# One diffusion layer on eight cores: the third block's rows loaded ahead of half a weight chunk, and its first norm placed two units sooner

## The chip, the cores and the metric

The kernel runs on the eight cores of one Trainium2 chip. Each core works on its own tokens with the same weights, and no core waits for another. The metric is the device time of the slowest core in microseconds. Each core has TensorE (matrix products into PSUM), VectorE, ScalarE and GpSimd (elementwise work), SyncE (issue of transfers) and 16 DMA engines that move data between HBM and SBUF.

## The reference

One layer of a hybrid backbone, cut here to what the change touches: the first norm and modulation, and the input projection that reads them.

```python
def trunk_layer(x, cond, lp, layer_idx, rope, k_ctx, v_ctx):
    shift1, scale1, gate1, shift2, scale2, gate2 = ada_modulation(cond, w_ada, b_ada)
    h = rmsnorm(x, n1) * (1 + scale1) + shift1
    proj = h @ w_in
    xf, q, k, v = jnp.split(proj, [D_FOURIER, D_FOURIER + D_QK, D_FOURIER + 2 * D_QK], axis=-1)
    q = rmsnorm(q.reshape(B, S, N_DIFF_HEADS, 2, DIFF_HEAD_DIM), qg)   # k likewise
    if rope is not None:
        q = apply_axial_rope(q, *rope)                                 # k likewise
    ...
    o = rmsnorm(diff_attention(q, k_all, v_all, lam), subg) * (1.0 - lam_init)
    x = x + gate1 * (jnp.concatenate([fourier_mix(xf), o], axis=-1) @ w_out)
    h2 = rmsnorm(x, n2) * (1 + scale2) + shift2
    return x + gate2 * conv_glu(h2, w_gate, w_up, conv_w, conv_b, w_down), k, v
```

D_MODEL is 1024, D_FOURIER 256, D_QK and D_ATTN 768. Each core takes one sample of 1024 tokens (rope, cached context) and two prompts of 256 tokens (no rope).

## The kernel before

Tokens stand along the free dimension, features along the partitions. A core's 1536 tokens are three blocks of 512: blocks 0 and 1 are the sample, block 2 the two prompts. x[b] holds a block as eight chunks k of 128 features, in f32; hT holds the normalised and modulated input in bf16. The program of each engine is an instruction stream of its own, written out by hand, in order; engines wait for each other by semaphores alone.

The first norm goes over the blocks in the order n1_blocks = (2, 0, 1), so the third block to be normed is block 1, x[1]. For each block ScalarE squares the rows in four quarters of two chunks (square_x, L880), TensorE sums the squares over the features with a matrix of ones (sumsq1, L477), ScalarE makes the reciprocal root by logarithm and exponential (rstd_of, L884 and L886), and VectorE multiplies quarter by quarter (norm1, L1114). For the first two blocks ScalarE and VectorE then share the modulation into hT; for the third VectorE does all eight chunks itself, two behind each quarter (h_on_dve, L1124).

The input projection is 42 units. A unit is one slice m of 128 output columns for one block: eight matmuls over k (project, L510). The list order names them: units 0 to 15 take m = 2, 3, 0, 1, 4, 5, 6, 7, each for block 2 and then block 0. Units 4 to 7 are so the Fourier input, m = 0 and 1, whose results are only copied out (L920). Units 0 to 3 and 8 to 15 are queries. A query or key unit u has a tail: square on ScalarE (L925), a mean square on TensorE at the next step (mean_square, L519), logarithm and exponential on ScalarE (L932, L934), the normalisation on VectorE (normalised, L1160). If its block is of the sample, as in units 1, 3, 9, 11, 13 and 15, then come a cast and a product with the cosine on GpSimd (L1412, L1417), a rotation on TensorE at step u + 3 (rotate, L526), and product and sum on VectorE (roped, L1171 and L1174). Unit 16 is the first that reads block 1's hT. Value rows (values, L610 and L612) come in from step 16 on.

All engines walk through the same steps t. At a step TensorE runs project(t), then the sums of squares whose entry in sq1_at is the step before, the mean square of unit t - 1 and the rotation of unit t - 3. ScalarE runs the copy or square of unit t, the root of unit t - 1, and then the squares that sq1_at gives to this step and the root that rstd1_at gives to it. VectorE runs roped(t - 3), normalised(t - 1), and then what xn1_at gives to the step: (2, 0, 1) is the first quarter of the third block. Four PSUM banks serve the projection: unit u waits until the result of unit u - 4 is read.

The projection's weights lie in HBM in f32 as five groups of 512 columns (m // 4) and are cast on their way to bf16. Groups 0 and 1 come in halves of 256 columns: d_win[0] for columns 256 to 511 of group 0 (m = 2, 3), d_win0b for its columns 0 to 255 (m = 0, 1), d_win[1] and d_win1b for the halves of group 1. GpSimd issues these, the blocks 0 and 1 of x and the first modulation weights in one go at the start of the program, and so they stand in one queue. A half group is 0.5 MB, a quarter of a block 0.5 MB as well. SyncE issues block 2 and small tables; a table for the Fourier part waits for the third block's second product (xn_ok, L1509).

Of the kernel before, what the change touches and what calls it, by code (L numbers as in the profile page):

```python
# [24 lines left out]
def build_nc():  # L25
    nc = bass.Bass("TRN2", target_bir_lowering=False)

    def din(name, shape, dt=F32):
        return nc.dram_tensor(name, list(shape), dt, kind="ExternalInput").ap()
# [11 lines left out]
    w_in = din("w_in", [5, 128, 8, 512])  # L41
# [15 lines left out]
    with es:  # L57
# [3 lines left out]
        def sem(name):  # L61
            return es.enter_context(nc.semaphore(name))
# [25 lines left out]
        def carve(off, shape, dt=F32):  # L88
            n = 1
            for s_ in shape[1:]:  # L90
                n *= s_
            if dt == F32:
                assert off + 4 * n <= ARENA_BYTES
                ap = arena[:, off // 4: off // 4 + n]
            else:
                assert off + 2 * n <= ARENA_BYTES
                ap = arena[:, off // 4: off // 4 + n // 2].bitcast(BF16)
            if len(shape) == 3:
                ap = ap.rearrange("p (a b) -> p a b", a=shape[1])
            elif len(shape) == 4:  # L100
                ap = ap.rearrange("p (a b c) -> p a b c", a=shape[1], b=shape[2])
            return ap
# [24 lines left out]
        win_slots = [carve(o_, [128, 8, 512], BF16) for o_ in (R0 + 61728, R0 + 69920, R0 + 78112, 0, 8192)]  # L127
# [64 lines left out]
        d_win0b, d_win1b = sem("d_win0b"), sem("d_win1b")  # L192
# [83 lines left out]

            return (0, 1, 6)[i]

        sq1_at = [(2, 0, 5), (2, 1, 6), (2, 2, 7), (2, 3, 7)]
        rstd1_at = {8: 2}  # L280
        xn1_at = {8: (2, 0, 1), 9: (2, 1, 2), 10: (2, 2, 3), 11: (2, 3, 4)}


        T_UH, T_U, T_POS, T_PR = 18, 19, (24, 26), 28
# [1094 lines left out]
        def pool_program(h):  # L1379
# [8 lines left out]
                h.dma_start(out=wa0[4 + qq], in_=w_ada[qq]).then_inc(d_wa0[4 + qq], 16)  # L1388
            h.dma_start(out=win_slots[0][:, :, 256:512], in_=w_in[0][:, :, 256:512]).then_inc(d_win[0], 16)
            h.dma_start(out=ropeT, in_=c_rope).then_inc(d_rope, 16)  # L1390
            h.dma_start(out=win_slots[0][:, :, 0:256], in_=w_in[0][:, :, 0:256]).then_inc(d_win0b, 16)
            for q in range(4):
                h.dma_start(out=x[1][:, 2 * q:2 * q + 2, :], in_=xT[:, 1, 2 * q:2 * q + 2, :]).then_inc(d_x[1][q], 16)
            h.dma_start(out=win_slots[1][:, :, 0:256], in_=w_in[1][:, :, 0:256]).then_inc(d_win[1], 16)
            h.dma_start(out=win_slots[1][:, :, 256:512], in_=w_in[1][:, :, 256:512]).then_inc(d_win1b, 16)
            h.wait_ge(h_d, h_count(h_dve, 1, 7))
# [143 lines left out]

        sp_program(nc.sync)
        pool_program(nc.gpsimd)
        pe_program(nc.tensor)
        act_program(nc.scalar)
# [114 lines left out]
```

## Time and profile before

| | us |
|---|---|
| three runs | 765.54, 768.44, 782.89 |
| median | 768.44 |
| the profiled execution, its own time | 766.26 |
| its span, first to last instruction of the slowest core | 765.2 |
| spans of the cores 0 to 7 | 765.2, 761.3, 761.0, 762.1, 760.6, 760.0, 765.2, 762.2 |
| TensorE busy with matmuls on core 0 | 691.3 |
| VectorE, ScalarE, GpSimd busy on core 0 | 382.6, 357.0, 128.5 |

All times in rows are counted from the first instruction of the core. Matmuls are pipelined and their ends are modelled: a unit's row of 1.89 us overlaps with the next one by 0.16.

### The profile page before, as it was taken

To read this page: it belongs to the slowest core of one execution; us is meant where nothing else is said; L and a number is where in the kernel's file an instruction comes from. 1 tells how busy PE (TensorE), PEld (TensorE's weight loads), DVE (VectorE), ACT (ScalarE), POOL (GpSimd) and SP (SyncE) were. 2 spreads that over 40 slices of the span, in tenths; PEclk is the share of its full clock that TensorE was granted. 3 is DMA by queue.
4 is the path that set the end of the run, shared out by engine and by line. 5 is a ranking of instruction groups with operands and counts; after the bars stand their busy time and mean duration, and the time that the engine had idled before them with its cause. 6 is when DMAs were issued, how large, how long until landed. Compare 5 with 4: busy or idle time off the path is not lost.

```text
span 765.2 us, 13221 instructions; the slowest of 8 cores (760.0 to 765.2 us)
## 1 busy us (share of the span) xinstructions
PE 691.3 (90%) x4522; PEld 343.6 (45%) x4522; DVE 382.6 (50%) x682; ACT 357.0 (47%) x466; POOL 128.5 (17%) x178
## 2 busy tenths in 40 slices
PE   1339799999798998999799999999999999999998
PEld 0124354454465665555444444444444444444443
DVE  0342836566357767444676755555555555211111
ACT  2327546556888899888825533333233333000000
POOL 6001225356222213010013001110011000000000
PEclk9859999999989999999999999999999999999999
DMA  8999813812595619600009903322333122311111
GB/s 236 158 203 211 171 44 60 202 48 92 88 157 93 111 27 177 128 3 1 1 2 159 158 1 55 51 38 52 55 56 56 34 43 39 82 66 55 53 59 55
DMA packets 29600, 64.64 MB, mean 84 GB/s; under 512 B 5344, under 2 KB 12896, under 8 KB 28384
## 3 DMA queue, kind: packets, MB, share of 16 engines
q0 software_dynamic: 20640, 50.34, 37.2%
q1 hardware_dynamic: 8896, 13.46, 5.2%
q8 instruction: 39, 0.64, 0.4%
q14 instruction: 25, 0.20, 0.1%
HBM read 93.15 MB, written 9.44 MB: 134 GB/s over the span
## 4 chain that ended last, share of the span: by engine, by line
PE 75%; DVE 9%; DMA 5%; issue 5%; ACT 4%; POOL 1%; DVEq 0%; another core or an unknown queue 0%; ACTq 0%; POOLq 0%
PE ps_all L864 15%; PE ps_all L815 14%; PE ps_all L826 14%; PE ps_all L510 8%; PE ps_all L728 7%; DMA arena<-w_ada 5%; PE ps_all L707 4%; PE ps_all L612 3%; ACT arena L1018 2%; PE ps_all L775 2%; PE ps_all L668 2%; DVE arena L1290 2%; PE ps_all L610 1%; DVE arena L1238 1%; PE ps_all L519 1%
## 5 line engine op out<-in xcount | busy, mean ns | idle before, releaser
L1018 ACT ACTIVATE arena<-ps_all 128x1024 bf16<-128x1024 f32 x156 | 151.2, 1026 | 20.1 <-PE ps_all L708 19.5
L864 PE MATMUL ps_all<-arena 128*128 128x512 bf16 x528 | 114.1, 379 | 0.0
L826 PE MATMUL ps_all<-arena 128*128 128x512 bf16 x504 | 112.4, 379 | 0.8 <-DVE arena L1361 0.8
L815 PE MATMUL ps_all<-arena 128*128 128x512 bf16 x504 | 112.4, 379 | 0.7 <-DVE arena L1303 0.7
L728 PE MATMUL ps_all<-arena 128*128 128x129 bf16 x1248 | 97.3, 223 | 2.7 <-issue 1.4
L728 PEld LDWEIGHTS ps_all<-arena 128*128 128x128 bf16 x1248 | 72.2, 98 | 35.3 <-issue 34.5
L510 PE MATMUL ps_all<-arena 128*128 128x512 bf16 x336 | 82.6, 391 | 5.1 <-DVE arena L1124 3.8
L864 PEld LDWEIGHTS ps_all<-arena 128*128 128x128 bf16 x528 | 51.6, 98 | 62.4 <-issue 0.3
L826 PEld LDWEIGHTS ps_all<-arena 128*128 128x128 bf16 x504 | 49.3, 98 | 60.5 <-issue 1.2
L815 PEld LDWEIGHTS ps_all<-arena 128*128 128x128 bf16 x504 | 49.3, 98 | 60.4 <-issue 1.2
L1071 ACT ACTIVATE arena<-arena 128x1536 f32<-128x1536 f32 (+1 forms) x22 | 31.3, 1424 | 84.4 <-DVE arena L1364 75.6
L707 PE MATMUL ps_all<-arena 64*128 64x512 bf16 (+1 forms) x168 | 60.9, 374 | 6.8 <-ACT arena L1018 5.6
L1375 DVE SCALAR_TENSOR_TENSOR arena<-ps_all,mods,arena 128x512 f32<-128x512 f32 x24 | 18.0, 751 | 93.6 <-PE ps_all L864 93.6
L708 PE MATMUL ps_all<-arena 64*128 64x512 bf16 (+1 forms) x168 | 61.4, 377 | 0.0
L1368 DVE TENSOR_TENSOR arena<-arena,ps_all 128x512 bf16<-128x512 f32 x63 | 39.6, 683 | 37.2 <-ACT arena L1071 37.2
L1357 DVE SCALAR_TENSOR_TENSOR arena<-ps_all,vec,arena 128x1023 f32<-128x1023 f32 x22 | 28.2, 1282 | 58.6 <-ACT arena L1068 55.9
L510 PEld LDWEIGHTS ps_all<-arena 128*128 128x128 bf16 x336 | 33.2, 100 | 46.1 <-issue 11.8
L1063 ACT ACTIVATE arena<-ps_all,vec 128x1024 f32<-128x1024 f32 x22 | 26.5, 1203 | 48.5 <-PE ps_all L815 48.5
L1160 DVE SCALAR_TENSOR_TENSOR arena<-ps_all,vec,arena 128x512 f32<-128x512 f32 (+1 forms) x36 | 26.9, 748 | 29.0 <-ACT arena L934 27.5
L1481 POOL DMA_DIRECT2D arena<-w_gate x19 | 10.4, 547 | 161.8 <-PE ps_all L826 153.4
L925 ACT ACTIVATE arena<-ps_all 128x512 bf16<-128x512 f32 x36 | 21.5, 597 | 33.6 <-PE ps_all L510 33.1
L1475 POOL TENSOR_TENSOR arena<-arena 128x512 f32<-128x512 f32 x18 | 19.0, 1056 | 106.2 <-DVE arena L1238 106.2
(155 smaller groups left out, 802.0 us busy)
## 6 DMA issues: line engine op xcount, KB each, us to landing
arena<-w_ada POOLq DMA_DIRECT2D x24, 512.0 KB, 8.2
arena<-xT POOLq DMA_DIRECT2D x3, 2048.0 KB, 12.3
yT<-arena SPq DMA_DIRECT2D x24, 256.0 KB, 2.1
arena<-w_gate POOLq DMA_DIRECT2D x22, 256.0 KB, 3.9
arena<-w_up POOLq DMA_DIRECT2D x22, 256.0 KB, 4.6
arena<-w_down POOLq DMA_DIRECT2D x8, 704.0 KB, 7.9
arena<-xT POOLq DMA_DIRECT2D x8, 512.0 KB, 34.6
arena<-w_in POOLq DMA_DIRECT2D x3, 1024.0 KB, 36.9
```

Of the source, the lines that this page charges most:

```text
L510: ins = h.matmul(bank(pj_banks[u % 4]), win_slots[g][:, k, mc * 128:(mc + 1) * 128], hT[:, k, b * 512:(b + 1) * 512], start=(k == 0), stop ...
L707: h.matmul(bank(pr[0], n, c0), kt[0:64, :], q[0:64, :], start=True, stop=True)
L708: ins = h.matmul(bank(pr[1], n, c0), kt[64:128, :], q[64:128, :], start=True, stop=True)
L728: ins = h.matmul(o_region(r), E[:, r // 4, qb * 128:(qb + 1) * 128], v_tile(g, ti, qb), start=first and r % 3 == 0, stop=last, skip_group_ ...
L815: ins = h.matmul(bank(ffn_bank(f, b)), wg(f)[:, k, :], hT[:, k, b * 512:(b + 1) * 512], start=(k == 0), stop=(k == 7))
L826: ins = h.matmul(bank(ffn_bank(f, 3 + b)), wu(f)[:, k, :], hT[:, k, b * 512:(b + 1) * 512], start=(k == 0), stop=(k == 7))
L864: ins = h.matmul(bank(down_bank(j)), wd[d_][:, f, :], uT[:, f, b * 512:(b + 1) * 512], start=(f == 0), stop=(f == NFC - 1))
L1018: h.activation(out=E.rearrange("p c n -> p (c n)"), in_=ps_all[:, pr[0] * 512: pr[0] * 512 + 1024], func=AF.Exp, scale=0.125).then_inc(e_o ...
L1071: h.activation(out=t1[:, 0:cols], in_=t1[:, 0:cols], func=AF.Silu).then_inc(si_ok, 1)
L1160: h.scalar_tensor_tensor(out=dst, in0=src_, scalar=gcol, in1=ln_r[v % 2], op0=ALU.mult, op1=ALU.mult).then_inc(qn_ok, 1)
L1357: h.scalar_tensor_tensor(out=t1[:, 1:1024], in0=gs[:, 0:1023], scalar=w0, in1=t1[:, 1:1024], op0=ALU.mult, op1=ALU.add).then_inc(cv_ok, 1)
L1368: h.tensor_tensor(out=uT[:, f, b * 512:(b + 1) * 512], in0=t1[:, b * 512:(b + 1) * 512], in1=bank(ffn_bank(f, 3 + b)), op=ALU.mult).then_i ...
```

## The change

The four issues of the third block's quarters move ahead of the issue of group 0's columns 0 to 255, in the same queue. The squares of the third block move from steps 5, 6, 7, 7 to 4, 4, 5, 5, and with them the sums on TensorE one step behind each; its root from step 8 to 6; its four products with their modulations from steps 8 to 11 to steps 6 to 9. The number of instructions and of bytes stays as it was.

```diff
@@ -276,9 +276,9 @@
-        sq1_at = [(2, 0, 5), (2, 1, 6), (2, 2, 7), (2, 3, 7)]
-        rstd1_at = {8: 2}
-        xn1_at = {8: (2, 0, 1), 9: (2, 1, 2), 10: (2, 2, 3), 11: (2, 3, 4)}
+        sq1_at = [(2, 0, 4), (2, 1, 4), (2, 2, 5), (2, 3, 5)]
+        rstd1_at = {6: 2}
+        xn1_at = {6: (2, 0, 1), 7: (2, 1, 2), 8: (2, 2, 3), 9: (2, 3, 4)}
@@ -1388,9 +1388,9 @@
             h.dma_start(out=ropeT, in_=c_rope).then_inc(d_rope, 16)
-            h.dma_start(out=win_slots[0][:, :, 0:256], in_=w_in[0][:, :, 0:256]).then_inc(d_win0b, 16)
             for q in range(4):
                 h.dma_start(out=x[1][:, 2 * q:2 * q + 2, :], in_=xT[:, 1, 2 * q:2 * q + 2, :]).then_inc(d_x[1][q], 16)
+            h.dma_start(out=win_slots[0][:, :, 0:256], in_=w_in[0][:, :, 0:256]).then_inc(d_win0b, 16)
             h.dma_start(out=win_slots[1][:, :, 0:256], in_=w_in[1][:, :, 0:256]).then_inc(d_win[1], 16)
```

## Rows read from the trace of the kernel before

**Rows 1.** The chain that ended last, on core 0, by engine: share of the span.
```profile
PE 75%; DVE 9%; DMA 5%; issue 5%; ACT 4%; POOL 1%; DVEq 0%; another core or an unknown queue 0%; ACTq 0%; POOLq 0%
```

**Rows 2.** Issues by source line, core 0: ns of issue, first to last start; issue to landing.
```profile
L1390 POOL DMA_DIRECT2D arena<-c_rope x1: 550/550/550, 8.9 to 8.9; - x1
...
DMA to landing us min/median/max: 47.7/47.7/47.7
...
L1391 POOL DMA_DIRECT2D arena<-w_in x1: 891/891/891, 9.4 to 9.4; - x1
...
DMA to landing us min/median/max: 51.8/51.8/51.8
...
L1393 POOL DMA_DIRECT2D arena<-xT x4: 547/550/553, 10.3 to 11.8; - x4
...
DMA to landing us min/median/max: 52.6/54.3/56.2
...
L1394 POOL DMA_DIRECT2D arena<-w_in x1: 896/896/896, 12.4 to 12.4; - x1
...
DMA to landing us min/median/max: 59.5/59.5/59.5
```

**Rows 3.** Timeline, TensorE of core 0, units 0 to 8: start, length, what [idle before].
```profile
52.11 5.97 PE L510 MATMUL ps_all<-arena 128*128 128x512 bf16 x16 [3.79 <-DVE arena L1124]
...
62.02 1.89 PE L510 MATMUL ps_all<-arena 128*128 128x512 bf16 x8
...
72.14 1.89 PE L510 MATMUL ps_all<-arena 128*128 128x512 bf16 x8 [1.32 <-DMA arena<-w_in]
```

**Rows 4.** Timeline, TensorE of core 0, rotations of units 9 and 11, units 15, 16.
```profile
84.27 0.38 PE L526 MATMUL ps_all<-arena,cbf 128*128 128x512 bf16 x1 [1.61 <-POOL arena L1412]
84.64 1.89 PE L510 MATMUL ps_all<-arena 128*128 128x512 bf16 x8
...
91.72 0.59 PE L526 MATMUL ps_all<-arena,cbf 128*128 128x512 bf16 x1 [3.04 <-POOL arena L1412]
92.10 3.06 PE L510 MATMUL ps_all<-arena 128*128 128x512 bf16 x8
...
95.22 1.89 PE L510 MATMUL ps_all<-arena 128*128 128x512 bf16 x8
```

**Rows 5.** Core 6: units 4 and 16 on TensorE; landings of the third block's quarters.
```profile
63.28 1.89 PE L510 MATMUL ps_all<-arena 128*128 128x512 bf16 x8
...
96.40 2.77 PE L510 MATMUL ps_all<-arena 128*128 128x512 bf16 x8
...
DMA to landing us min/median/max: 53.8/55.1/56.6
```

**Rows 6.** Windows, core 0: stretch, length, busy us of engines, granted clock, DMA share, GB/s.
```profile
92.00:95.00 3.00, 3.00 (x9) 1.17 (x9) 2.05 (x3) 0.17 (x1) 0.87 (x2) 0.59 0.34 87
98.00:130.00 32.00, 30.02 (x163) 15.11 (x162) 17.13 (x26) 15.53 (x30) 13.39 (x15) 1.00 0.18 45
```

**Rows 7.** Timeline, ScalarE of core 0: copy of unit 4, a root's end, two squares.
```profile
64.01 0.60 ACT L920 ACTIVATE arena<-ps_all 128x512 bf16<-128x512 f32 x1
...
65.28 0.63 ACT L934 ACTIVATE arena<-arena 128x512 f32<-128x512 f32 x1
...
70.98 1.99 ACT L880 ACTIVATE arena<-arena 128x1024 bf16<-128x1024 f32 x2
```

**Rows 8.** Timeline, VectorE and GpSimd of core 0: quarter, normalisation, rope, normalisations, cast.
```profile
76.49 1.23 DVE L1114 TENSOR_TENSOR arena<-arena 128x1024 f32<-128x1024 f32 x1 [6.17 <-ACT arena L886]
...
78.76 0.75 DVE L1160 SCALAR_TENSOR_TENSOR arena<-ps_all,vec,arena 128x512 bf16<-128x512 f32 x1
...
88.53 0.68 DVE L1171 TENSOR_TENSOR arena<-ps_all,arena 128x512 f32<-128x512 f32 x1
...
89.92 1.40 DVE L1160 SCALAR_TENSOR_TENSOR arena<-ps_all,vec,arena 128x512 f32<-128x512 f32 x2
...
90.86 0.61 POOL L1412 CAST arena<-arena 128x512 bf16<-128x512 f32 x1 [5.44 <-DVE arena L1160]
```

## The prediction

> **What bounds the kernel now.** I read the page's chain first: TensorE holds three quarters of it, so a microsecond by which TensorE's in-order work is shifted in an early stage reaches the end, unless something later waits for a fixed time and swallows it [rows 1]. Cores 0 and 6 have the longest span, by the table above, so both have to be followed. Next the landings of the transfers that the change reorders, then TensorE's timeline over the units that they feed, each time looking at the bracket with what ended a wait.
>
> On core 0 the transfers of GpSimd's queue land in the order of issue, one after the other: the rope table at 8.9 + 47.7 = 56.6 us, the half chunk of group 0 (columns 0 to 255) at 9.4 + 51.8 = 61.2 us, the third block's four quarters from 10.3 + 52.6 = 62.9 to 11.8 + 56.2 = 68.0, the first half of group 1 at 12.4 + 59.5 = 71.9 [rows 2]. All were issued by 13.3 us: they wait in the queue, not for their issue. TensorE begins unit 4, the first Fourier unit and the first reader of the half chunk, at 62.02, 0.8 us after it lands [rows 2, 3]. That margin is the whole cover of this load, and it is the row to look at here.
>
> Behind it TensorE stands three times: 1.32 us ahead of unit 8 for group 1, 1.61 us ahead of the rotation of unit 9, and 3.04 us ahead of the rotation of unit 11, after which unit 15 takes 3.06 us where a unit takes 1.89 [rows 3, 4]. The two rotations wait for GpSimd's cast, which waits for VectorE's normalisation, which stands in the queue behind the third block's products. So there is something to win: 1.32 + 1.61 + 3.04 + 1.17 = 7.1 us.
>
> **The part that costs: the order of the loads.** The same 2.5 MB go through the same queue, the half chunk last. It then lands when the last quarter lands now, since as many bytes are ahead: 68.0 us. The quarters come 4.6 us sooner, the time from the rope table's landing to the half chunk's, but nobody waits for them today. Unit 8 began 0.24 us after its landing (72.14 against 71.9), so unit 4 begins at about 68.2 instead of 62.02: a stall of 6.2 us [rows 2, 3]. Behind it on TensorE's queue stand the mean square of unit 3, the rotation of unit 1 and everything after, so ScalarE, VectorE and GpSimd run dry too. On core 6 it is 11.8 + 56.6 + 0.24 - 63.28 = 5.4 us [rows 5]. The price of the transfers' own length is bounded by their spacing now: the quarters' last three took 5.1 us and group 1's half 3.9 us [rows 2]; if the half chunk is as quick as that one, and not as slow as its own 4.6 us of now, the stall is 0.7 us shorter. I keep 6.2, with 5.5 as the lower end.
>
> GpSimd's queue is moved past too: the half chunk's issue goes behind four issues of 0.55 us, from 9.4 to 11.6 us. Nothing is behind them but two more loads that land 60 us later: no cost.
>
> **TensorE's clock.** The wait of 3.04 us let the granted clock fall: 92 to 95 us has 0.59, that is the 1.2 GHz level for most of it [rows 6], and the unit there took 1.17 us more. The first units of the projection, after 3.79 us of waiting, took 5.97 us for 16 matmuls; two units at full speed are twice 1.73 us (1.89 less the modelled tail of 0.16) and the tail, 3.62: 2.35 us more [rows 3]. After 1.32 and 1.61 us the next unit ran in 1.89 [rows 3, 4]. A stall of 5 to 6 us is longer than both that led to the lower level, so unit 4 runs at it. At half speed the unit's 1.73 us become 3.46: I take +1.7 us, between the ends of 1.17 and 2.35. What is left of the slow stretch in unit 5 falls into a wait for ScalarE, shown next, and costs nothing.
>
> **The part that gains: squares, logarithm and products two units sooner.** No instruction is added or removed; all are placed again. I count from E, the end of unit 4's matmuls (62.02 + 1.73 = 63.75 now [rows 3]).
>
> *ScalarE.* Copy and reciprocal root of unit 3 end at E + 2.0 (64.01 to 65.28, and 0.63), two squares of a quarter at E + 4.0 (1.99 for two), copy of unit 5 and two more squares at E + 6.45 [rows 7]. The squares now stand behind unit 4's copy and unit 3's root, which was not so before.
>
> *TensorE.* Unit 5 ends at E + 2.2; the sums of the first two quarters, now behind it, wait for their squares until E + 4.1 and end at E + 4.55: a new wait of 1.9 us. Unit 6 ends at 6.3, the other sums at 7.0 after a short wait, the rotation of unit 3 at 7.2, unit 7 at 8.95. Unit 8 finds its weights there (71.9 is long past), so the 1.32 us are gone. Units 8 to 11 with a mean square each take 1.94: they end at 10.7, 12.4, 14.35 and 16.3.
>
> *VectorE.* The third block's root is there at E + 8.6 (sums, 0.78, 0.63), the rotated sum of unit 3 is done at 9.0. A quarter's product with its two modulations takes 2.27 us (76.49 to 78.76), a normalisation 0.75 [rows 8]. Three quarters without anything between end at 15.9, unit 8's normalisation at 16.65, the fourth quarter at 18.9, unit 9's normalisation at 19.65, its cast on GpSimd (about 0.2 to start, 0.61) at 20.4. The rotation of unit 9, behind unit 12, could begin at 18.7: it still waits 1.8 us, as it waits 1.61 now. Then VectorE is free: rope of unit 9 (1.39) and the normalisation of unit 11 end at 23.2, the cast at 24.0, before TensorE comes to that rotation at 24.6 [rows 8]. The 3.04 us and the fall of the clock behind them go, and no other wait is late there.
>
> *Sum.* Unit 16, the first of the third block, begins at E + 26.8; now it begins at 95.22, that is E + 31.5 [rows 4]. So the edits without the loads' order would win 4.7 us on core 0. On core 6 E is 63.28 + 1.73 = 65.01 and unit 16 begins at 96.40, E + 31.4: 4.6 us [rows 5].
>
> **Together.** Core 0: + 6.2 (stall) + 1.7 (clock) - 4.7 = +3.2 us; core 6: + 5.4 + 1.7 - 4.6 = +2.5 us. From 98 to 130 us TensorE is busy 30.0 of 32 us at full clock and its short waits are for other engines [rows 6], so the shift stays to the end. The profiled execution took 766.26 us (span 765.2 and 1.1 around it); with 3.2 that is 769.5. The three runs before lie at 765.54, 768.44 and 782.89; the profiled one is between the two low ones, and 769.5 is 0.1% above the median shown.
>
> **Rivals.** *A: the half chunk lands early after all, and it becomes faster.* A transfer is spread over several engines that need not be equally far, so the half chunk could be complete while a quarter is not. If it still landed by 62.0, the gain of 4.7 would stand alone: 761.6. It decides at the point where stall and clock make 4.7: with the fall of the clock a landing at 64.8 us, without it 66.5. Against it: the half chunk, the four quarters and group 1's half land strictly in the order of their issue [rows 2], and the last engine to finish sets a landing. The Trainium skill, page "DMA: Bandwidth & Descriptors", section "Two DMAs through the same engine are not ordered", says that nothing orders transfers across the 16 engines; by that rule taken alone the half chunk could land first, the result of this rival, and the landings on record do not show it. Chance 0.12.
>
> *B: the new waits let the clock fall again.* The waits at unit 5 (1.9 us) and at the rotation of unit 9 (1.8 us) come soon after a slow stretch, and are longer than the 1.61 us that did no harm. If each led to a slow stretch as the 3.04 us did, 1.2 to 2.4 us come on top for each: +3.2 + 2.4 to +3.2 + 4.8, so 771.9 to 774.3. For it: both lie between the longest wait without and the shortest with a fall. Against it: they are nearer to 1.61 than to 3.04. Chance 0.18.
>
> *C: the two sides cancel.* With a half chunk as quick as group 1's half (stall 5.5), with the lower end of the clock (1.17), and with the rotation of unit 9 not waiting because VectorE's quarters run without the 0.4 us gaps at their starts (a gain of 1.6 more), it is 5.5 + 1.2 - 6.3 = +0.4 us: 766.7, no change. Chance 0.13.
>
> **How the numbers follow.** My forecast, slower by 1.5 to 5 us, has 0.57. 769.5 is its value. The range goes from 764.8 (below C by its scatter: the low runs before differ by 2.9 us from each other) to 774.5 (the upper end of B), and leaves out A. A difference under 2%, 15 us, is what a measurement of this kernel can't tell from no change, and every case lies within it: faster by over 2% 0.01, within 0.96, slower 0.03.
>
> **What would show it.** In the trace after: the half chunk's landing near 68 us and the quarters from 58.3 to 63.4; ahead of unit 4 a TensorE wait of 4 to 6 us put down to the weight load, and a slow unit 4 with a granted clock near half; no wait for a load ahead of unit 8; a wait for ScalarE's squares of about 2 us behind unit 5; a wait of about 1.8 us at unit 9's rotation and none at unit 11's; unit 16 beginning at about 98.5 on core 0. The prediction is wrong if the half chunk lands before 65 us, if the clock stays up through the wait, or if a load or a store later in the kernel waits for a fixed time and takes the shift in.

## The result, and the profile after

In twenty runs of each, taken in turn, the changed kernel has a median of 768.67 us and the kernel before 765.33 us. The ratio is 1.0042, with a 95% interval from 1.0029 to 1.0054: slower by 0.0042 x 765.3 = 3.2 us. It is taken from the 16 and 17 executions in which neither half of the chip's cores ran at a lower clock than the other; the rest took up to 90 us longer, whatever the kernel. The difference is clear of the scatter, and small.

The profiled execution of the changed kernel took 768.44 us. Its slowest core is core 3, with a span of 767.4 us. Landings on that core, from the views by source line (answering to [rows 2]: first the quarters of the third block, then the half chunk, then group 1's first half):

```profile
L1392 POOL DMA_DIRECT2D arena<-xT x4: 558/562/566, 9.4 to 11.0; - x4
...
DMA to landing us min/median/max: 51.9/53.4/55.2
...
L1393 POOL DMA_DIRECT2D arena<-w_in x1: 898/898/898, 11.5 to 11.5; - x1
...
DMA to landing us min/median/max: 57.6/57.6/57.6
...
L1394 POOL DMA_DIRECT2D arena<-w_in x1: 881/881/881, 12.4 to 12.4; - x1
...
DMA to landing us min/median/max: 60.3/60.3/60.3
```

The quarters are there from 61.3 to 66.2 us, the half chunk at 69.1, group 1's half at 72.7: again in the order of issue. The timeline of TensorE on the same core (start, length, what, idle before):

```profile
61.80 1.89 PE L510 MATMUL ps_all<-arena 128*128 128x512 bf16 x8
...
69.27 3.57 PE L510 MATMUL ps_all<-arena 128*128 128x512 bf16 x8 [5.36 <-DMA arena<-w_in]
72.64 0.63 PE L519 MATMUL ps_all<-arena,cbf 128*128 128x512 bf16 x1
...
73.49 2.54 PE L510 MATMUL ps_all<-arena 128*128 128x512 bf16 x8
...
76.87 0.59 PE L477 MATMUL ps_all<-arena,cbf 128*128 128x512 bf16 x2 [0.35 <-ACT arena L880]
...
80.10 5.34 PE L510 MATMUL ps_all<-arena 128*128 128x512 bf16 x24
...
93.28 0.38 PE L526 MATMUL ps_all<-arena,cbf 128*128 128x512 bf16 x1 [1.71 <-POOL arena L1412]
...
97.50 0.38 PE L526 MATMUL ps_all<-arena,cbf 128*128 128x512 bf16 x1
...
99.65 1.89 PE L510 MATMUL ps_all<-arena 128*128 128x512 bf16 x8
```

Unit 3 begins at 61.80 and its mean square (72.64) has to stand behind unit 4. Unit 4 waits 5.36 us for its weights, which have landed 0.2 us before it starts, and takes 3.57 us instead of 1.89. Units 7 to 9 then run in one row (24 matmuls from 80.10 on): no wait for group 1. The rotation of unit 9 waits 1.71 us, that of unit 11 (97.50) not at all, and unit 16 begins at 99.65, which is 27.0 us after the end of unit 4 (72.64); before, it was 31.5 [rows 3, 4].

The waits view of TensorE, the stretch from 55 to 78 us, has the wait on every core; these are the longest and the shortest, cores 0 and 4:

```profile
core 0 of [0, 1, 2, 3, 4, 5, 6, 7], span 763.9 us
...
PE ps_all L510 <- DMA arena<-w_in: 5.9, 1, 5.9
```
```profile
core 4 of [0, 1, 2, 3, 4, 5, 6, 7], span 765.6 us
...
PE ps_all L510 <- DMA arena<-w_in: 4.1, 1, 4.1
```

And the windows of core 3 (stretch, its length, busy us of TensorE's matmuls and loads, VectorE, ScalarE, GpSimd, then granted clock, DMA share, GB/s) tell of the clock:

```profile
64.00:69.20 5.20, 0.00 (x0) 0.00 (x0) 1.40 (x2) 1.64 (x3) 1.83 (x2) 0.88 1.31 170
69.20:73.00 3.80, 3.73 (x9) 1.31 (x10) 0.00 (x0) 0.06 (x1) 0.00 (x0) 0.50 1.16 150
...
77.00:82.00 5.00, 5.00 (x24) 2.25 (x23) 1.45 (x3) 4.01 (x6) 0.92 (x1) 1.00 1.01 162
...
98.00:130.00 32.00, 29.95 (x163) 15.10 (x162) 17.98 (x26) 18.23 (x36) 11.96 (x15) 1.00 0.10 31
```

On this core it fell during the wait, was at 0.50, the 1.2 GHz level, for unit 4, and back at 1.00 by 77 us. The last row is as before, 29.95 busy us against 30.02 [rows 6]: the stage behind takes the shift over as it comes.

### The profile page after: what moved, and what is told of

Same layout as the page of the kernel before. It is cut to its first block, busy times and chain, and to the rows that moved or that the text cites. A ratio compares the mean times of both kernels' runs of the same rounds, so it can differ in the third digit from the quotient of the medians.

```text
span 767.4 us, 13221 instructions; the slowest of 8 cores (763.7 to 767.4 us)
## 1 busy us (share of the span) xinstructions
PE 690.3 (90%) x4522; PEld 343.6 (45%) x4522; DVE 381.4 (50%) x682; ACT 356.6 (46%) x466; POOL 127.6 (17%) x178
## 4 chain that ended last, share of the span: by engine, by line
PE 74%; DVE 8%; DMA 6%; ACT 5%; issue 5%; POOL 1%; another core or an unknown queue 1%; DVEq 0%; ACTq 0%; POOLq 0%
PE ps_all L864 15%; PE ps_all L815 14%; PE ps_all L826 14%; PE ps_all L510 7%; PE ps_all L728 7%; DMA arena<-w_ada 6%; PE ps_all L707 4%; PE ps_all L775 3%; ACT arena L1018 3%; PE ps_all L612 3%; PE ps_all L668 2%; PE ps_all L610 1%; DVE arena L1290 1%; DVE arena L1238 1%; PE ps_all L519 1%
```

## The experiments

*Theory L*, that of the prediction: the loss is the wait for the half chunk and the slow unit behind it, and the steps by themselves gain. *Theory S*, the rival: the steps make the loss, since four squares now stand on ScalarE ahead of unit 5's copy and TensorE waits for them, while the loads' order is hidden. The ratios, all against the kernel before:

| run | loads | steps | ratio | 95% interval |
|---|---|---|---|---|
| changed kernel | changed | changed | 1.0042 | 1.0029 to 1.0054 |
| e1_steps_only | before | changed | 0.9947 | 0.9932 to 0.9961 |
| e2_order_only | changed | before | 1.0100 | 1.0085 to 1.0116 |
| e3_two_quarters | two quarters ahead | changed | 0.9981 | 0.9969 to 0.9994 |
| e4_fill | changed | changed, wait filled | 1.0028 | 1.0014 to 1.0042 |
| e5_spread | before | sums and products later | 0.9981 | 0.9967 to 0.9994 |
| e6_last_product | before | fourth product at step 12 | 0.9945 | 0.9923 to 0.9966 |
| e7_shared | before | changed, modulation shared | 0.9948 | 0.9931 to 0.9966 |

**The steps alone.** Against the changed kernel:

```diff
+            h.dma_start(out=win_slots[0][:, :, 0:256], in_=w_in[0][:, :, 0:256]).then_inc(d_win0b, 16)
             for q in range(4):
                 h.dma_start(out=x[1][:, 2 * q:2 * q + 2, :], in_=xT[:, 1, 2 * q:2 * q + 2, :]).then_inc(d_x[1][q], 16)
-            h.dma_start(out=win_slots[0][:, :, 0:256], in_=w_in[0][:, :, 0:256]).then_inc(d_win0b, 16)
```

> The squares, sums, root and products two units sooner, as in the changed kernel, but the half chunk of group 0 in its old place, ahead of the third block's rows. Theory L (the loss is the wait for the half chunk and the slow unit behind it, the steps gain): no wait for a load ahead of units 4 and 8; unit 16 begins 27.0 us after the end of unit 4, as in the changed kernel, instead of 31.5, so 4.5 us less than before, a ratio of 0.994. Theory S (the loss is made by the steps: the squares keep ScalarE from unit 5, TensorE waits for them and for the rotation of unit 9, and the loads' order costs nothing): +3 us or more against before, a ratio of 1.004.

Measured: 0.9947, that is 4.1 us less. TensorE on core 1, the slowest:

```profile
63.00 1.89 PE L510 MATMUL ps_all<-arena 128*128 128x512 bf16 x8
64.73 0.38 PE L519 MATMUL ps_all<-arena,cbf 128*128 128x512 bf16 x1
...
67.97 0.59 PE L477 MATMUL ps_all<-arena,cbf 128*128 128x512 bf16 x2 [0.93 <-ACT arena L880]
68.92 0.59 PE L477 MATMUL ps_all<-arena,cbf 128*128 128x512 bf16 x2 [0.35 <-ACT arena L880]
...
85.33 0.38 PE L526 MATMUL ps_all<-arena,cbf 128*128 128x512 bf16 x1 [1.71 <-POOL arena L1412]
...
91.71 1.89 PE L510 MATMUL ps_all<-arena 128*128 128x512 bf16 x8
```

Unit 4 follows at once, at full speed. The waits for the squares and for the rotation are there, as theory S wants them, and from the end of unit 4 to unit 16 it is still 27.0 us: what S names is real and smaller than what the steps win. S falls. No wait for a load is left, so the third block's rows come early enough in their old place.

**The loads alone.** The kernel before with the four quarters ahead of the half chunk, nothing else.

> The half chunk behind the third block's rows, all steps as before the change. Theory L: a wait of 4 to 6 us ahead of unit 4 (median core 5.3), unit 4 at half speed (+1.7), the wait of 1.3 us ahead of unit 8 gone where there was one, the waits of 1.6 and 3.0 us at the rotations kept with the slow unit behind the second: +5.7 to +7 us against before, a ratio of 1.008. Theory S: within 0.5 us of before, a ratio of 1.000.

Measured: 1.0100, 7.7 us more, above the expectation's upper end of 7. The waits ahead of unit 4 are 3.5 to 6.5 us on the eight cores. TensorE on core 4, the slowest:

```profile
70.09 3.57 PE L510 MATMUL ps_all<-arena 128*128 128x512 bf16 x8 [4.12 <-DMA arena<-w_in]
73.46 0.63 PE L519 MATMUL ps_all<-arena,cbf 128*128 128x512 bf16 x1
73.89 0.63 PE L526 MATMUL ps_all<-arena,cbf 128*128 128x512 bf16 x1
74.31 3.87 PE L510 MATMUL ps_all<-arena 128*128 128x512 bf16 x16
...
101.00 0.38 PE L526 MATMUL ps_all<-arena,cbf 128*128 128x512 bf16 x1 [3.07 <-POOL arena L1412]
```

Two small operations of 0.63 for 0.38 and units 5 and 6 in 3.87 for 3.62 add 0.75 us of slow stretch that here no wait for the squares takes up, and the wait for group 1 that should have been saved stood before only on core 0. Both parts together, -4.1 and +7.7, make +3.6; the changed kernel has +3.2.

**Half the dose.** The half chunk between the second and the third quarter, with the changed steps.

```diff
-            for q in range(4):
+            for q in range(2):
                 h.dma_start(out=x[1][:, 2 * q:2 * q + 2, :], in_=xT[:, 1, 2 * q:2 * q + 2, :]).then_inc(d_x[1][q], 16)
             h.dma_start(out=win_slots[0][:, :, 0:256], in_=w_in[0][:, :, 0:256]).then_inc(d_win0b, 16)
+            for q in range(2, 4):
+                h.dma_start(out=x[1][:, 2 * q:2 * q + 2, :], in_=xT[:, 1, 2 * q:2 * q + 2, :]).then_inc(d_x[1][q], 16)
```

> The changed kernel with the half chunk between the second and the third quarter of the third block's rows: half of the dose. Theory L: two quarters of 1.7 us are behind it again, so it lands 3.4 us sooner; the wait ahead of unit 4 is 2 to 2.6 us, and the clock may fall or not at that length: +2.3, +0 to +1.7, -4.5 us against before, that is -2.2 to -0.5, a ratio of 0.997 to 0.999. Theory S: as the changed kernel, 1.004. If landings were not in the order of issue, the wait would be gone altogether and the ratio 0.994.

Measured: 0.9981, 1.5 us less, within the expected range. The waits ahead of unit 4 are 0.3 to 2.7 us, 1.8 on average, where 2 to 2.6 were expected. The longest, on core 4, left the clock as it was:

```profile
65.89 1.89 PE L510 MATMUL ps_all<-arena 128*128 128x512 bf16 x8 [2.72 <-DVE arena L1160]
```

(The wait is put down to VectorE, whose part had long been done: the half chunk landed at 65.6 us, 0.3 before unit 4. On the other cores it is the weight load.) So the loss follows the number of bytes put ahead of the half chunk, none, two quarters or four, and the landings follow the issue.

**The wait filled.** The changed kernel, with matmuls in the wait whose result nobody reads. The wait for ada_ev in the edit, long past by then, only makes sure that their bank is free.

```diff
                 h.wait_ge(d_win[g], 16)
+                if u == 4:
+                    h.wait_ge(ada_ev, 2)
+                    for n in range(24):
+                        h.matmul(bank(7), win_slots[0][:, n % 8, 256:384], hT[:, n % 8, 1024:1536], start=True, stop=True)
```

> The changed kernel with 24 more matmuls of 512 columns ahead of unit 4, into a bank that nobody reads: they fill some 5.2 us of the wait and end before the half chunk lands. What is measured is the price of the clock's fall alone. Theory L: unit 4 takes 1.89 us instead of 3.4 to 3.6, the two small operations behind it 0.4 instead of 0.6, unit 16 begins 1.7 to 2.1 us sooner: against before +1.2 us, a ratio of 1.0015. If the slow unit is hidden behind the wait for ScalarE's squares, as theory S has it, it changes nothing: 1.004.

Measured: 1.0028, 1.1 us less than the changed kernel and between the two expectations. Core 1, the slowest:

```profile
62.74 5.34 PE L496 MATMUL ps_all<-arena 128*128 128x512 bf16 x24
69.26 1.89 PE L514 MATMUL ps_all<-arena 128*128 128x512 bf16 x8 [1.17 <-DMA arena<-w_in]
```

The weights still land at about 69 us; unit 4 now runs in 1.89 us, on all eight cores. In the changed kernel it takes 2.69 to 3.57, and unit 16 stands 27.0 us behind its end in both kernels, so the rows give the fall a price of 0.8 to 1.7 us, 1.5 on average. The two ratios give 1.1, but their intervals overlap: the time alone does not show a price. The fill also cost a little itself: on cores 2, 3, 5 and 6 it left no wait, and on core 5 unit 4 began 0.6 us after the landing instead of 0.2.

**A better placing?** With the loads in their old order, three kernels went after the two waits that e1 still has. The first puts the sums behind the projections and two products behind the normalisations:

```diff
         sq1_at = [(2, 0, 4), (2, 1, 4), (2, 2, 5), (2, 3, 5)]
+        sum1_at = [(2, 0, 6), (2, 1, 6), (2, 2, 7), (2, 3, 7)]
-        rstd1_at = {6: 2}
-        xn1_at = {6: (2, 0, 1), 7: (2, 1, 2), 8: (2, 2, 3), 9: (2, 3, 4)}
+        rstd1_at = {7: 2}
+        xn1_at = {7: (2, 0, 1), 8: (2, 1, 2), 10: (2, 2, 3), 13: (2, 3, 4)}
...
-                for i, q, t_ in sq1_at:
-                    if t == t_ + 1:
+                for i, q, t_ in sum1_at:
+                    if t == t_:
                         sumsq1(i, q)
```

> The half chunk in its old place; squares at steps 4, 4, 5, 5; their sums on TensorE at 6, 6, 7, 7 behind the projections, so that units 6 and 7 no longer stand behind the wait for ScalarE's squares; root at step 7; the products at steps 7, 8, 10 and 13, so that the normalisations of units 8 to 12 go ahead of the third and the fourth. Theory L and the working by steps: the wait behind unit 5 (0.9 + 0.35 us) and the one ahead of unit 9's rotation (1.7 us) both go, and unit 16 begins 23.5 us after the end of unit 4, which is TensorE's own work without a wait, instead of 27.0: 8 us less than before, a ratio of 0.990. If VectorE's products then come too late for unit 16, it stands there for up to 3 us: 0.994, as with the steps alone. Theory S has no gain in any placing of the steps: 1.000 or more.

Measured: 0.9981, less gain than the plain steps: a miss. TensorE, core 4, the slowest, from unit 9's rotation on:

```profile
81.16 0.38 PE L527 MATMUL ps_all<-arena,cbf 128*128 128x512 bf16 x1 [0.79 <-POOL arena L1413]
...
86.37 0.38 PE L527 MATMUL ps_all<-arena,cbf 128*128 128x512 bf16 x1 [0.83 <-POOL arena L1413]
...
92.66 0.38 PE L527 MATMUL ps_all<-arena,cbf 128*128 128x512 bf16 x1 [1.91 <-POOL arena L1413]
...
93.87 3.46 PE L613 MATMUL ps_all<-arena 128*128 128x512 bf16 x8
```

The one wait has become three, at the rotations of units 9, 11 and 13, and behind them a value product ran at half speed (here and on cores 0 and 7). The waits for the squares are gone, as expected; but from the end of unit 4 to the first value product, behind the rotation of unit 13, it is 29.8 to 30.4 us on the eight cores, more than the 29.2 of e1.

The second changes VectorE's order alone, the fourth product from step 9 to 12:

```diff
-        xn1_at = {6: (2, 0, 1), 7: (2, 1, 2), 8: (2, 2, 3), 9: (2, 3, 4)}
+        xn1_at = {6: (2, 0, 1), 7: (2, 1, 2), 8: (2, 2, 3), 12: (2, 3, 4)}
```

> The steps of the changed kernel with the half chunk in its old place, and the fourth product at step 12, behind the normalisations of units 9, 10 and 11, instead of step 9. Only VectorE's order is another one. If the rotation of unit 9 waits because its normalisation stands behind the fourth product, its wait of 1.7 us goes, and none comes at unit 11's: 6 us less than before, a ratio of 0.992, against 0.9947 with the fourth product at step 9. If the rotation waits for something else (GpSimd, the root of unit 9 on ScalarE), the wait stays and the ratio is 0.9947.

Measured: 0.9945, as e1. Half of the expectation came: unit 9's rotation no longer waits. The rest did not, on core 7:

```profile
82.98 0.38 PE L526 MATMUL ps_all<-arena,cbf 128*128 128x512 bf16 x1
...
87.75 0.38 PE L526 MATMUL ps_all<-arena,cbf 128*128 128x512 bf16 x1 [0.39 <-POOL arena L1412]
...
92.95 0.38 PE L526 MATMUL ps_all<-arena,cbf 128*128 128x512 bf16 x1 [0.76 <-POOL arena L1412]
```

The third takes work off VectorE, four of the eight modulations, to ScalarE:

```diff
-        h_dve = [(0, 2, 3, 5, 6), (0, 2, 3, 5, 6), tuple(range(8))]
-        h_act = [(1, 4, 7), (1, 4, 7), ()]
+        h_dve = [(0, 2, 3, 5, 6), (0, 2, 3, 5, 6), (0, 2, 4, 6)]
+        h_act = [(1, 4, 7), (1, 4, 7), (1, 3, 5, 7)]
...
                     rstd_of(rstd1_at[t])
+                if t - 1 in xn1_at:
+                    h_on_act(*xn1_at[t - 1])
...
                     h.wait_ge(h_d, h_count(h_dve, 2, 7))
+                    h.wait_ge(h_a, h_count(h_act, 2, 7))
```

> The steps of the changed kernel with the half chunk in its old place, and four of the third block's eight modulations (chunks 1, 3, 5, 7) given from VectorE to ScalarE, one at each of the steps 7 to 10, as in the other two blocks. Moving the fourth product only moved the wait from unit 9's rotation to those of 11 and 13. If VectorE's whole work from the third block's root to unit 13's normalisation is what sets this stage, 2 us less of it shorten the wait of 1.7 us at unit 9's rotation to 0.5 or less, and none comes later: 5 to 6 us less than before, a ratio of 0.9925 to 0.993. If ScalarE, busy with three instructions of each unit, then becomes late with its roots, or if the wait is on GpSimd, nothing is won against 0.9947.

Measured: 0.9948, nothing against e1 that the interval can tell: a miss. The rotations no longer wait for the cast on any core, but a mean square now waits for ScalarE's logarithm, and unit 16 stands 26.2 us behind unit 4's end (66.57 on core 2) where e1 has 27.0:

```profile
85.88 0.38 PE L519 MATMUL ps_all<-arena,cbf 128*128 128x512 bf16 x1 [0.26 <-ACT arena L932]
86.11 0.38 PE L526 MATMUL ps_all<-arena,cbf 128*128 128x512 bf16 x1
...
92.73 1.89 PE L510 MATMUL ps_all<-arena 128*128 128x512 bf16 x8
```

So e1 is the version to keep: it beats both kernels, by 0.53% the one before and by some 0.95% the changed one (0.9947 against 1.0042).

## Why the prediction was right, step by step

*The stall.* Worked out as 6.2 us on core 0 and 5.4 on core 6; measured 5.9 and 5.5, and 4.1 to 5.9 over the eight cores. Its cause is shown twice: without the reordering it is gone, with half of it it is 0.3 to 2.7. The working rests on landings in the order of issue, and all nine traces have them on all eight cores; rival A, which needed the opposite, is out. The half chunk itself was quicker than its 4.6 us of before: 69.1 - 66.2 = 2.9 us on core 3, 2.7 to 4.3 over the cores. The lower end of that term was nearer than the value taken. What held is the wait and not the clock time: on core 0 the half chunk landed at 65.8 us and not near 68, and TensorE's first unit began at 50.07 and not at 52.11, so both ends of the wait stood 2 us sooner in that execution.

*The clock.* Taken as +1.7 us on unit 4; core 3's row has 3.57 - 1.89 = 1.68, the eight cores 0.8 to 1.7. The smallest is core 4's, where the clock fell only after unit 4 had begun. One end of the prediction's range rests on a row that it misread: the 5.97 us of the first units do not show a fall behind 3.79 us of waiting, since core 0's granted clock stood at 0.50 before that wait began:

```profile
40.00:48.00 8.00, 1.38 (x42) 1.30 (x43) 1.23 (x3) 0.00 (x0) 0.00 (x0) 0.50 1.06 163
```

So of the two rows that it called a fall behind a wait, only the one of 3.04 us is one; the value taken, half speed for one unit, came out. That the rest of the slow stretch is hidden was right where it says it: with the new steps (2.54 for unit 5 on core 3, and then only 0.35 us of waiting for the squares). In the kernel with the loads alone it was not hidden.

*The gain of the steps.* Worked out as 26.8 us from unit 4 to unit 16 in place of 31.5; measured 27.0 on core 3, and 27.0 with the steps alone. As a gain the 4.7 us are too much for most cores: counted from the end of unit 4 to the first value product it is 4.3 on core 0, 5.2 on core 6 and 3.4 to 3.8 on the others, whose stage before was shorter; the mean of 4.0 is what the steps alone gave in time, 4.1. Single waits: 1.71 us at unit 9's rotation (1.8 worked out), none at unit 11's (none), 0.93 + 0.35 us behind unit 5 at full clock (1.9 worked out; the modelled end of the unit hides part of that).

*The sum.* +3.2 us forecast for core 0, 3.2 measured as a ratio. It is the sum on the slowest core; core 0 was not the slowest in the profile after, core 3 was, with its half chunk 3.3 us later than core 0's (69.1 against 11.5 + 54.3 = 65.8). Core 0's own span even fell, from 765.2 to 763.9 us: it began 2.0 us sooner and took 2.6 less behind the first value product. The sum does hold where it was worked out, inside the core. From unit 3 to the first value product core 0 took 97.37 - 60.08 = 37.3 us before and 98.66 - 58.13 = 40.5 after, +3.2; core 6 has +2.2 against 2.5 forecast, the eight cores 1.4 to 3.5. Core 0 before, then after:

```profile
60.08 1.89 PE L510 MATMUL ps_all<-arena 128*128 128x512 bf16 x8
...
97.37 1.04 PE L610 MATMUL ps_all<-arena 128*128 128x256 bf16 x8
```
```profile
58.13 1.89 PE L510 MATMUL ps_all<-arena 128*128 128x512 bf16 x8
...
98.66 1.03 PE L610 MATMUL ps_all<-arena 128*128 128x256 bf16 x8
```

So the match of the measured time to a tenth is partly luck, the parts are not. And a difference under 2%, which the prediction held for one that can't be told from none, could be told here: the interval excludes 1.

*Rivals B and C.* After the stretch of unit 4 the clock did not fall again behind the new waits (1.00 from 77 to 130 us, on all eight cores), so B did not come. C needed a quicker half chunk, a cheap clock and no wait at unit 9: only the first held.

What stays open: why e6 and e7, each of which removes the wait at unit 9's rotation, do not beat e1. In e6 the wait only moved, in part behind unit 16: to the first value product it is 29.1 us from the end of unit 4, where e1 has 29.2. In e7 it is 28.3, so 0.9 us are won in this stage, and they are lost later: from there to the end it is 666.5 us against 665.4, averages over the cores. Where the projection ends every kernel has the same three short waits on TensorE, of about 0.45, 1.5 and 0.3 us; behind them the granted clock fell on all eight cores in e7's profile, and on four in e1's. The 9 us from the first of them on, core 0 of e7 and of e1:

```profile
188.59:197.59 9.00, 7.09 (x62) 4.28 (x62) 2.06 (x4) 7.58 (x10) 2.80 (x5) 0.81 0.51 105
```
```profile
188.66:197.66 9.00, 7.08 (x76) 4.23 (x77) 2.06 (x4) 8.86 (x11) 2.81 (x5) 1.00 0.53 113
```

A clock of 0.81 where 1.00 was possible is some 1.7 us of such a core's time (0.19 x 9), an estimate from these rows. The kernel before has the fall on three cores, the changed one on six; whether the placing decides it or chance, one profiled execution of each can't tell.

## What to carry to other kernels

When a load is moved ahead of another in one queue, expect the one that is passed to land about when the last of the passing ones landed before (here, on average over the cores, 67.3 us against 66.8; single cores differ by up to 2.9): compare that time with the start of its first reader before looking at what the earlier load could gain. Placing work into idle steps and reordering the loads that feed it are two edits with two prices; here the work gained 4 us with the loads it already had, and the reordering alone cost 8. A wait that ends at one instruction of a chain on a full engine comes back at the next one when only the order is changed.

## What the runs showed of the hardware that was not expected

Between the projection's units, a wait of TensorE of 2.72 us left the clock at full speed (e3, core 4), and behind waits of 3.04 us and more it fell [rows 4, 6]. But the longest wait alone does not decide it: in e5 three waits of 0.8, 0.8 and 1.9 us within 12 us, none of them long, ended in a value product of 3.46 us on core 4, and likewise on cores 0 and 7, while the other five cores kept 1.00 through the same waits. The window there, on core 4:

```profile
92.00:96.00 4.00, 3.34 (x15) 1.76 (x16) 2.31 (x4) 1.02 (x2) 2.08 (x3) 0.75 0.14 31
```

VectorE is slower where GpSimd works beside it. In e6 the fourth product's two modulations ran beside a cast and a product on GpSimd, core 7:

```profile
79.16 1.00 DVE L1124 TENSOR_SCALAR arena<-arena,G,mods 128x512 bf16<-128x512 f32 x2
...
87.14 2.05 DVE L1124 TENSOR_SCALAR arena<-arena,G,mods 128x512 bf16<-128x512 f32 x2
```
```profile
82.12 0.61 POOL L1412 CAST arena<-arena 128x512 bf16<-128x512 f32 x1 [12.80 <-DVE arena L1160]
...
86.09 1.41 POOL L1412 CAST arena<-arena 128x512 bf16<-128x512 f32 x1 [2.13 <-DVE arena L1160]
```

Alone, the two modulations take 1.00 us and the cast 0.61; together 2.05 and 1.41. The Trainium skill, page "SBUF — State Buffer", section "Who interferes with whom", says that VectorE and GpSimd share one pair of ports, and that a VectorE instruction in a mode that uses this pair and an instruction of GpSimd keep each other out for a whole instruction, whichever comes first; these rows fit that, and no row shows the mode. The prediction had one price, 2.27 us, for every quarter: that holds as long as no quarter falls into a step in which GpSimd casts, as in e1, and is one reason why moving a product to a later step gives nothing. The kernel before had such a quarter too, its third: on core 0 the two modulations at 83.66 us take 2.05 and the cast of unit 9 at 82.61 takes 1.41. The new steps take it out of GpSimd's way, which by these rows should be part of their gain; no run separates it.
